# Even layer's mixer: chunk sums by halving, one bank per unit, decay through tanh and exp, key squares summed by ScalarE

### What is the reference?

```python
def rms_norm(x, g):
    return x * rsqrt(mean(x * x, -1) + EPS) * g

def mixer_attn_rglru(h, ...):               # h = rms_norm(x, g), 256 x 1024
    q, k, v, xr, gate = split(h @ w_in)      # five parts of width 512
    q, k = rms_norm(q, q_g), rms_norm(k, k_g)        # 4 heads of 128
    o_a = ...                                # masked attention, 4 heads
    xc = conv_b + sum(xpad[:, j:j + S] * conv_w[j] for j in range(4))
    r = sigmoid(xc @ ga_w + ga_b)            # by blocks of 128
    i = sigmoid(xc @ gx_w + gx_b)
    log_a = -8.0 * r * softplus(-lam)
    a = exp(log_a)
    u = sqrt(-expm1(2.0 * log_a)) * (i * xc)
    hs = scan(a, u)                          # h[t] = a[t] * h[t-1] + u[t]
    y_b = hs * gelu(gate)
    return concat([o_a, y_b]) @ w_out

def memory_xattn(h, mem_n, ...):             # k = rms_norm of 4 heads of 256
    ...
```

### Which lines change?

1. The first four units use the three-matmul form and one PSUM bank each (banks 0 to 3). The ScalarE copies and VectorE sums of halves go; the multiplication by the rows' factor reads PSUM directly.
2. Sums over eight chunks, one strided `tensor_reduce` before, are three contiguous additions of 1024, 512 and 256 elements.
3. With a = exp(-8 r softplus(-lam)), sqrt(1 - a^2) = (1 + a) sqrt(tanh(4 r softplus(-lam))). The kernel before got a from the tanh with reciprocals; now ScalarE computes a with Exp and the root straight from the tanh, and VectorE does one multiplication. GpSimd gets one more small step.
4. For the memory's keys ScalarE sums the squares (`accum_out`, one activation for each head and row tile), in place of one activation and a VectorE reduction.
5. The casts of the identity and the masks to bf16 go from VectorE to ScalarE.

```diff
--- before.py
+++ after.py
@@ -557,24 +557,22 @@
                 pe.wait_ge(*at("lo_half", k // 4))
             pe.wait_ge(*at("xlo", "x0", k))
             for h in range(2):
-                last = wide_tile(bank + h, u, 2 * k + h, b.xT, k, k == 0, k == KC - 1)
+                last = tile(b.pair(bank)[:, h, :], u, 2 * k + h, b.xT, k, k + h == 0, k == KC - 1 and h == 1)
         last.then_inc(*mark("unit", u))
     start_unit(U_XR, 0)
-    up_unit(U_XR + 1, 2)
+    head_unit(U_XR + 1, 1)
     pe.wait_ge(*at("d_ident"))
     stream_sums("x0", 4)
-    pe.wait_ge(*at("sum", "xr", 0))
-    up_unit(U_G, 0)
+    head_unit(U_G, 2)
     spread("x0", 4)
-    pe.wait_ge(*at("sum", "xr", 1))
-    up_unit(U_G + 1, 2)
+    head_unit(U_G + 1, 3)
     pe.wait_ge(*at("factor", "x0"))
 
-    def memory_sums_in_2(k):
+    def memory_sums_in_0(k):
         if k == 4:
-            pe.wait_ge(*at("sum", "gate", 1))
-            memory_sums("mem1", 2)
-    rows_units(U_QK, ((4, 5), (6, 7)), b.xT, 2, 512, 2, memory_sums_in_2)
+            pe.wait_ge(*at("scaled", "xr", 0))
+            memory_sums("mem1", 0)
+    rows_units(U_QK, ((4, 5), (6, 7)), b.xT, 2, 512, 2, memory_sums_in_0)
     pe.wait_ge(*at("ms_m", "mem1"))
     pe.wait_ge(*at("conv", 3))
     pe.wait_ge(*at("d_gates"))
@@ -585,7 +583,7 @@
             last = pe.matmul(ps[:, 2 + ch // 2, HALVES[ch % 2]], gw[:, 4 * g + ch, :], b.quad(2)[:, ch, :], start=True,
                              stop=True)
         last.then_inc(*mark("gmm", g))
-    pe.wait_ge(*at("sum", "gate", 1))
+    pe.wait_ge(*at("scaled", "gate", 1))
     gates(0)
     rows_units(U_V, ((0,), (1,)), b.xT, 1, 512, 4)
     pe.wait_ge(*at("sig", 0))
@@ -1031,6 +1029,17 @@
             act.wait_ge(*at(*ready[t]))
             act.activation(junks[t], srcs[t], ACT.Square).then_inc(*mark("hsq", tag, t))
 
+    def summed_squares(tag, srcs, junks, ready, col, heads):
+
+        n = 512 // heads
+        for t in range(NT):
+            act.wait_ge(*at(*ready[t]))
+            for h in range(heads):
+                c = col + t * heads + h
+                i = act.activation(junks[t][:, h * n:h * n + n], srcs[t][:, h * n:h * n + n], ACT.Square,
+                                   accum_out=b.stat[:, c:c + 1])
+            i.then_inc(*mark("hsq", tag, t))
+
     def exponentials(tag, i, bank, factors=None, sink=None):
         s = i % 2
         src = ps[:, bank, :].rearrange("p (t n) -> p t n", t=NT)
@@ -1144,22 +1153,21 @@
     highs(2)
     act.dma_start(b.tmp[:, 0:3, :], d["masks"].rearrange("p (a n) -> p a n", a=3)).then_inc(*landed("d_masks"))
     act.dma_start(b.pos_i[:, :], d["pos"]).then_inc(*landed("d_pos"))
-    hid15 = b.half(15, 0).rearrange("p (k n) -> p k n", k=2)
-    second_half(U_XR, hid15, 0, "xr", 0)
     highs(3)
     act.wait_ge(*at("d_mem1"))
     for c in range(4):
         memory_high("mem1", raw1, c)
-    second_half(U_XR + 1, hid15, 2, "xr", 1, ("sum", "xr", 0))
     highs(4)
     for c in range(4, KC):
         memory_high("mem1", raw1, c)
     act.wait_ge(*at("sqsum_x0"))
     act.activation(sq1, raw1, ACT.Square).then_inc(*mark("msq", "mem1"))
-    second_half(U_G, hid15, 0, "gate", 0, ("sum", "xr", 1))
     factor("x0", 4)
     highs(5)
-    second_half(U_G + 1, hid15, 2, "gate", 1, ("sum", "gate", 0))
+    act.wait_ge(*at("d_ident"))
+    act.activation(b.ident_b[:, :], b.c("ident"), ACT.Copy)
+    act.wait_ge(*at("d_masks"))
+    act.activation(b.neg_b[:, :, :], b.tmp[:, 0:2, :], ACT.Copy).then_inc(*mark("mask"))
     highs(6)
     highs(7)
     act.wait_ge(*at("lam", "abs"))
@@ -1185,7 +1193,7 @@
     act.wait_ge(*at("decay_rate"))
     act.wait_ge(*at("sig", 0))
     for ch in range(4):
-        th = act.activation(b.quad(3)[:, ch, :], b.quad(3)[:, ch, :], ACT.Tanh, scale=b.rg[:, 6, ch:ch + 1])
+        th = act.activation(b.quad(5)[:, ch, :], b.quad(3)[:, ch, :], ACT.Tanh, scale=b.rg[:, 6, ch:ch + 1])
     th.then_inc(*mark("decay_tanh"))
     highs(11)
     act.wait_ge(*at("unit", U_V + 1))
@@ -1199,16 +1207,19 @@
         act.wait_ge(*at("ctr", "k", t))
         act.activation(b.quad(4)[:, :, t * P:t * P + P], ps[:, 6 + t, :].rearrange("p (k n) -> p k n", k=4),
                        ACT.Copy).then_inc(*mark("kcol", "k", t))
-    act.wait_ge(*at("decay_sq"))
-    act.activation(b.arena[:, 3, :], b.arena[:, 3, :], ACT.Sqrt).then_inc(*mark("decay_root"))
+    act.wait_ge(*at("decay_tanh"))
+    act.activation(b.arena[:, 5, :], b.arena[:, 5, :], ACT.Sqrt).then_inc(*mark("decay_root"))
     highs(13)
+    for ch in range(4):
+        e = act.activation(b.quad(14)[:, ch, :], b.quad(3)[:, ch, :], ACT.Exp, scale=b.rg[:, 7, ch:ch + 1])
+    e.then_inc(*mark("decay_exp"))
 
     def key_squares(l, pair, banks):
         u = U_KEYS[l][pair]
         if pair:
             act.wait_ge(*at("hms", f"xk{l}0", 1))
-        head_squares(f"xk{l}{pair}", [ps[:, banks[t], :] for t in range(NT)], [b.half(15, t) for t in range(NT)],
-                     [("tile0", u + 1), ("unit", u + 1)])
+        summed_squares(f"xk{l}{pair}", [ps[:, banks[t], :] for t in range(NT)], [b.half(15, t) for t in range(NT)],
+                       [("tile0", u + 1), ("unit", u + 1)], 32 + 4 * pair, 2)
     exponentials("at0", 0, 4)
     key_squares(0, 0, (0, 1))
     exponentials("at0", 1, 5)
@@ -1560,29 +1571,38 @@
     def wide_factor(n):
         return b.factor().unsqueeze(1).broadcast_to([P, n, S])
 
-    def scaled(dst, name, j, of):
+    def scaled(dst, name, j, u, bank, of):
         dve.wait_ge(*at("factor", of))
-        dve.wait_ge(*at("sum", name, j))
-        dve.tensor_tensor(dst, dst, wide_factor(2), ALU.mult).then_inc(*mark("scaled", name, j))
+        dve.wait_ge(*at("unit", u))
+        dve.tensor_tensor(dst, b.pair(bank), wide_factor(2), ALU.mult).then_inc(*mark("scaled", name, j))
 
     def memory_low(tag, src, c):
         dve.wait_ge(*at("mhi", tag, c))
         dve.scalar_tensor_tensor(b.memT[:, c, 1, :], src[:, c, :], b.gain(tag)[:, c:c + 1], b.memT[:, c, 0, :].bitcast(F32),
                                  ALU.mult, ALU.subtract).then_inc(*mark("mlo", tag, c))
 
+    def chunk_sum(tag, sq, dst, done):
+
+        dve.tensor_tensor(sq[:, 0:4, :], sq[:, 0:4, :], sq[:, 4:8, :], ALU.add).then_inc(*mark("fold", tag, 0))
+        dve.wait_ge(*at("fold", tag, 0))
+        dve.tensor_tensor(sq[:, 0:2, :], sq[:, 0:2, :], sq[:, 2:4, :], ALU.add).then_inc(*mark("fold", tag, 1))
+        dve.wait_ge(*at("fold", tag, 1))
+        dve.tensor_tensor(dst, sq[:, 0, :], sq[:, 1, :], ALU.add).then_inc(*done)
+
     def memory_squares(tag, sq):
         dve.wait_ge(*at("msq", tag))
-        dve.tensor_reduce(b.acc_m(), sq.rearrange("p k n -> p n k"), AX.X, ALU.add).then_inc(*mark("sqsum_m", tag))
-
-    def head_norms(tag, dsts, srcs, junks, heads, width, col, em, em_ready, gain_row=None, between=None):
+        chunk_sum(tag, sq, b.acc_m(), mark("sqsum_m", tag))
+
+    def head_norms(tag, dsts, srcs, junks, heads, width, col, em, em_ready, gain_row=None, between=None, summed=False):
         def hv(ap):
             return ap.rearrange("p (h c) -> p h c", h=heads)
         dve.wait_ge(*at(*em_ready))
         for t in range(NT):
             ss = b.stat[:, col + t * heads:col + (t + 1) * heads]
             dve.wait_ge(*at("hsq", tag, t))
-            dve.tensor_reduce(ss, hv(junks[t]), AX.X, ALU.add).then_inc(*mark("hsum", tag, t))
-            dve.wait_ge(*at("hsum", tag, t))
+            if not summed:
+                dve.tensor_reduce(ss, hv(junks[t]), AX.X, ALU.add).then_inc(*mark("hsum", tag, t))
+                dve.wait_ge(*at("hsum", tag, t))
             dve.tensor_scalar(ss, ss, 1.0 / width, b.stat[:, em][:, t:t + 1], ALU.mult, ALU.add).then_inc(*mark("hms", tag, t))
         if between:
             between()
@@ -1598,7 +1618,7 @@
 
     def key_rows(l, pair, banks):
         head_norms(f"xk{l}{pair}", [b.k_rows(pair)[:, t, :] for t in range(NT)], [ps[:, banks[t], :] for t in range(NT)],
-                   [b.half(15, t) for t in range(NT)], 2, 256, 32 + 4 * pair, EMM, ("ms_m", "mem1"))
+                   [b.half(15, t) for t in range(NT)], 2, 256, 32 + 4 * pair, EMM, ("ms_m", "mem1"), summed=True)
 
     def largest(tag, i, bank, sink=None):
         nm = b.stat[:, SOFT + 8 * (i % 2):SOFT + 8 * (i % 2) + 2]
@@ -1725,28 +1745,23 @@
     lows(1)
     dve.wait_ge(*at("xsq", 0))
     dve.wait_ge(*at("xsq", 1))
-    dve.tensor_reduce(b.acc(), b.flat2(12).rearrange("p (k n) -> p n k", k=KC), AX.X,
-                      ALU.add).then_inc(*mark("sqsum_x0"))
+    chunk_sum("x0", b.flat2(12).rearrange("p (k n) -> p k n", k=KC), b.acc(), mark("sqsum_x0"))
     lows(2)
     dve.memset(b.xr()[:, :, 0:3], 0.0).then_inc(*mark("pad"))
-    hid15 = b.half(15, 0).rearrange("p (k n) -> p k n", k=2)
     raw1, sq1 = b.raw_mem(None)
     xr_in, gate4 = b.xr()[:, :, 3:259], b.quad(8)
-    halves_sum(xr_in[:, 0:2, :], hid15, 0, "sum", "xr", 0)
     lows(3)
     for c in range(4):
         memory_low("mem1", raw1, c)
```

(35 more changed lines are left out.)

### Where does the old version spend its time?

The page is one execution under the profiler, slowest core; times in us unless marked ns, Lnnn a source line. Parts: engine busy times, 40 slices in busy tenths (PEclk is TensorE's granted clock), DMA queues, the critical chain, the costliest instruction groups (busy, mean ns, idle before and its releaser), DMA issues.

```text
span 1689.7 us, 24298 instructions
## 1 busy us (share of the span) xinstructions
PE 1664.4 (99%) x10144; PEld 1477.7 (87%) x10144; DVE 1225.6 (73%) x1486; ACT 871.5 (52%) x1052; POOL 178.5 (11%) x167
## 2 busy tenths in 40 slices
PE   7999999999999999999999999999999999999998
PEld 6889998888999888888889898888888899898887
DVE  7986477665756777677767977778787668787763
ACT  6556455444545455455544554556555545465552
POOL 0401010011101001200022110003200021010002
PEclk9999999999999999999999999999999999999999
DMA  8444245455434565555554225555555645145551
GB/s 335 152 147 175 101 175 194 181 197 202 159 116 162 188 218 181 204 178 194 204 213 173 100 103 189 182 197 201 185 197 178 244 162 178 47 175 177 197 177 48
DMA packets 41726, 295.15 MB, mean 175 GB/s; under 512 B 4752, under 2 KB 5008, under 8 KB 7056
## 3 DMA queue, kind: packets, MB, share of 16 engines
q1 hardware_dynamic: 39456, 282.61, 46.7%
q10 hardware_dynamic: 2160, 10.98, 1.6%
HBM read 292.52 MB, written 1.05 MB: 174 GB/s over the span
## 4 chain that ended last, share of the span: by engine, by line
PE 90%; DVE 5%; ACT 2%; POOL 1%; issue 1%; DMA 0%; ACTq 0%; POOLq 0%
PE ps L342 38%; PE ps L341 19%; PE ps L330 4%; PE ps L332 4%; PE ps L331 4%; PE ps L339 4%; PE ps L375 2%; PE ps L376 2%; PE ps L377 2%; DVE w_lo L1499 2%; PE ps L340 2%; PE ps L849 2%; PE ps L833 1%; PE ps L499 1%; ACT w_hi L975 1%
## 5 line engine op out<-in xcount | busy, mean ns | idle before, releaser
L1499 DVE TENSOR_TENSOR w_lo<-raw,w_hi 128x2048 fp32r<-128x2048 f32 x268 | 612.0, 2286 | 201.3 <-ACT w_hi L975 197.6
L342 PE MATMUL ps<-xT,w_hi 128*128 128x512 f32 x1736 | 619.3, 396 | 0.0
L975 ACT ACTIVATE w_hi<-raw 128x2048 fp32r<-128x2048 f32 x268 | 509.9, 1904 | 184.4 <-PE ps L342 114.8
L341 PE MATMUL ps<-xT,w_lo 128*128 128x256 f32 x1736 | 484.7, 279 | 0.0
L342 PE MATMUL ps<-hT,w_hi 128*128 128x512 f32 x1147 | 405.2, 397 | 0.0
L342 PEld LDWEIGHTS ps<-xT,w_hi 128*128 128x128 f32 x1736 | 326.3, 188 | 67.4
L341 PEld LDWEIGHTS ps<-xT,w_lo 128*128 128x128 f32 x1736 | 327.8, 189 | 11.3
L341 PE MATMUL ps<-hT,w_lo 128*128 128x256 f32 x1147 | 321.4, 280 | 1.4 <-DVE hT L1689 1.4
L342 PEld LDWEIGHTS ps<-hT,w_hi 128*128 128x128 f32 x1147 | 215.4, 188 | 50.1
L341 PEld LDWEIGHTS ps<-hT,w_lo 128*128 128x128 f32 x1147 | 216.4, 189 | 4.7 <-DVE hT L1689 2.7
L1027 ACT ACTIVATE tmp<-ps 128x512 f32<-128x512 f32 x120 | 72.0, 600 | 254.3 <-PE ps L342 254.3
(11 more groups left out here) (271 smaller groups left out, 2033.9 us busy)
## 6 DMA issues: line engine op xcount, KB each, us to landing
raw<-weights_dram SPq DMA_DIRECT2D x264, 1024.0 KB, 4.8
tmp<-tap_diagonals_dram ACTq DMA_DIRECT2D x2, 1984.0 KB, 8.4
raw<-weights_dram SPq DMA_DIRECT2D x4, 768.0 KB, 4.2
tmp<-mem_dram ACTq DMA_DIRECT2D x2, 1024.0 KB, 6.9
x<-x_in_dram SPq DMA_DIRECT2D x2, 512.0 KB, 5.5
raw<-weights_dram SPq DMA_DIRECT2D x2, 512.0 KB, 6.9
arena<-mem_dram ACTq DMA_DIRECT2D x1, 1024.0 KB, 9.6
arena<-pool_mat_dram ACTq DMA_DIRECT2D x1, 1024.0 KB, 6.2
```

The costliest lines, as they stand in the source:

```text
L341: pe.matmul(ps[:, bank, 0:S], lo, src[:, k, 0, :], start=False, stop=False)
L342: return pe.matmul(ps[:, bank, :].rearrange("p (a n) -> p a n", a=2), hi, src[:, k, :, :], start=False, stop=last)
L975: act.activation(b.hi(u, slice(0, width(u))), b.raw(u, slice(0, width(u))), ACT.Copy).then_inc(*mark("hi", u))
L1499: dve.tensor_tensor(b.lo(u, cs), b.raw(u, cs), b.hi(u, cs).bitcast(F32), ALU.subtract).then_inc(*mark("lo", u))
```

### How fast was the old version?

| what | before |
| --- | --- |
| measured time, median of 3 | 1690.99 us |
| profiled execution, its own time | 1691.0 us |
| span of the profile | 1689.7 us |
| TensorE matmul (PE) | 1664.4 us busy, 99% |
| VectorE (DVE) | 1225.6 us busy, 73% |
| ScalarE (ACT) | 871.5 us busy, 52% |
| GpSimd (POOL) | 178.5 us busy, 11% |
| DMA | 295.15 MB, mean 175 GB/s |
| VectorE from 40 to 50 us, from 80 to 90 us | 9.86 us, 9.93 us busy |
| TensorE from 110 to 120 us | 8.96 us busy |

### What was expected?

TensorE, busy for 99% of the span, was taken to bound the kernel, so only its waits could be won: 1.0 + 0.7 + 1.4 - 0.2 = 2.9 us, forecast 1688.0 us, range 1685.8 to 1689.8 us.

### Did it help?

New time over old: 0.9981, so close to no change.

The changed kernel takes 1688.16 us (median of 19 runs, 1687.29 to 1688.70), against 1691.06 us (19 runs, 1690.90 to 1693.01) for the kernel before: ratio 0.9981, 95% interval 0.9974 to 0.9987. The difference of medians is 2.9 us.

What follows compares the result with a forecast made beforehand.

Steps and rivals of the forecast that it cites:

- the four terms: TensorE's early waits: 1.0 us at the diagonal, 0.7 low part, 1.4 key rows, minus 0.2 last head's probabilities; sum 2.9 us.
- the diagonal comes 1.0 us earlier and TensorE still waits for it: At TensorE's 1.9 us wait for the rows' factor's diagonal: two sums of halves go ahead of the mean; gain 1.0 us.
- the two forms cost about the same: TensorE's matmuls: three of 256 columns cost about what a 512 and a 256 column one do.
- the long GpSimd power behind the mean stays: Between the mean and TensorE's wait for the diagonal: a long GpSimd power and the diagonal, 0.48 us, stay.
- the 0.7 us wait for a low part goes: TensorE's wait for a low part goes because VectorE's list ahead is shorter; gain 0.7 us.
- the 1.4 us wait for the key rows goes: TensorE's key-row wait goes with the 6.56 us reciprocals and the key reductions ahead; gain 1.4 us.
- the 1.0 us wait for the last head's probabilities stays and grows by 0.2 us: TensorE's wait there grows 0.2 us: VectorE takes the scan and, ahead of it, the new multiplication, as long as 1.22 us.
- everything else removed is in slack: Other removed work gains nothing; behind 130 us VectorE and ScalarE wait for TensorE, so a shift persists.
- ScalarE's longer list could make high parts late and the kernel slower: Strongest opposing case: added ScalarE work holds up the scan's chain, 1692.5 us; chance 0.04 of over 0.2% slower.

### Why was the prediction right, and where it was off?

The prediction gave 1688.0 us, a sum of 2.9 us less; 1688.16 us was measured, 2.9 us less than 1691.06 us, which is 0.17% and so just inside the 0.2% that it held the likelier. That the sum came out to 0.2 us is in part luck: read from TensorE's steps in a trace near the median the four terms were 0.75, 0.72, 1.57 and -0.32 us, where the sum had 1.0, 0.7, 1.4 and -0.2 us.

**The main cause, as it was argued and as it was measured.** TensorE is busy for 99% of the span in both kernels, and the change takes 22 us of work off VectorE; only three of TensorE's waits for VectorE near the start pay. With decay, key squares and casts changed alone the kernel took 1688.84 us, 2.15 us less than the 1690.99 us of its batch: there the waits of 1.4 us (for the rows of the memory's keys) and 0.7 us (for the low part of unit 8, the first of the v columns) were gone, and the 1.9 us wait for the diagonal matrix of the rows' factor stood. With one bank per unit and the chunk sums by halving alone it took 1690.40 us, 0.6 us less: there the 1.4 and 0.7 us waits stood and the 1.9 us wait had shrunk to 1.2 us. The two halves hardly overlap, 0.6 + 2.15 = 2.75 us of 2.9 us. Which share of the 0.6 us is the banks' and which the chunk sums', no run shows.

**That the diagonal comes 1.0 us earlier and TensorE still waits for it, a gain of 1.0 us.** Slightly too much. In a trace near the median the mean of squares came 1.07 us earlier (27.02 instead of 28.09 us), but the power behind it took 2.81 instead of 2.60 us; the spread, TensorE's matmul behind the diagonal, came 0.86 us earlier, and one unit later 0.75 us were left: a unit in the three-matmul form took 5.93 us (31.13 to 37.06 us) where the two-matmul form took 5.82 us (31.99 to 37.81 us). That the two forms cost about the same was off by 0.1 us a unit.

**That the long GpSimd power behind the mean stays.** Right near the median and wrong in the fastest execution, for the power is not long by itself. It took 2.60 us before and 2.81 us in a trace of the changed kernel near the median, and 0.70 us in the fastest execution, where it began 0.01 us ahead of VectorE's 2.3 us subtraction of two SBUF tensors instead of behind it; the diagonal then began at 29.33 us instead of 30.24 us. The Trainium skill, "SBUF — State Buffer", section "Who interferes with whom", says that a VectorE instruction with two SBUF inputs contends with a GpSimd instruction that reads SBUF, and that the order of issue decides who blocks. For GpSimd the traces agree, 0.70 against 2.60 to 2.81 us; VectorE lost next to nothing the other way round, as its subtraction took 2.32 us behind the short power and 2.29 us elsewhere. A short power doesn't guarantee an early diagonal: in the trace of the kernel with the decay's new multiplication moved ahead of the first head's maximum it took 0.70 us too, but the low part ahead of the diagonal came later, as its unit's high part did, and the diagonal began at 30.18 us.

**That the 0.7 us wait for a low part goes, as VectorE's list ahead of it is shorter.** Right, and the cause is narrower than was said. With one bank per unit and the chunk sums alone the list was shorter too and the wait stayed at 0.7 us, since TensorE came as much earlier as VectorE did. With the new decay alone it stayed as well. With the new decay and the casts on ScalarE it went, and the time fell to 1689.55 us, 1.57 us less, against 0.6 us less for the decay alone. So it is the two casts, of the identity and the masks, 0.9 us of VectorE's work right ahead of that low part.

**That the 1.4 us wait for the key rows goes with the reciprocals and the key reductions.** Right that it goes, and removing the reciprocals is enough: with the new decay alone that wait is gone. But this doesn't keep the gain: the kernel took 1690.38 us, 0.6 us less, and the wait for the last head's probabilities rose from 1.0 to 1.8 us. With the summed key squares added to the decay and the casts it was 1.4 us. They take 1.4 us of reductions off VectorE on that chain, but only some 0.5 us show, for VectorE then waits 0.68 us there for GpSimd's power and 0.32 us for a high part. The key squares alone were not run.

**That the 1.0 us wait for the last head's probabilities stays and grows by 0.2 us, with the new multiplication in its chain.** Right: it grew to 1.4 us, 0.3 us at that step of TensorE. With the multiplication put where VectorE is idle, ahead of the first head's maximum, that wait was 0.9 us and the kernel took 1687.29 us, 3.7 us less than the kernel before in its batch. Moving 1.2 us won 0.5 us at that wait, for VectorE's next maximum then had to wait 0.74 us for TensorE.

**That everything else removed is in slack.** Right: TensorE's waits behind 150 us are the same in both kernels, although the two sums over a memory's chunks and four more key reductions are cheaper there too.

**That ScalarE's longer list could make high parts late and the kernel slower.** This did not come: ScalarE's work grew by 3.4 us in all, and with the decay, the squares and the casts on it VectorE's chain came 2.1 us earlier.

### What carries over to other kernels?

When one engine bounds the kernel, give each of its waits an owner: the work on the other engine's list between the previous point where the two meet and this one. Work removed ahead of the previous meeting point moves both engines and leaves the wait as it is, as the 0.7 and 1.4 us waits showed when only the first four units and the chunk sums were changed. Then look one wait further down, for a chain that isn't shortened as well gives back what was won (0.8 of 1.4 us with the new decay alone), and try the removal together with its neighbours before it is judged. Don't size a step by the trace of the fastest execution: its spread was 0.7 us earlier than in a trace near the median.

### What did the runs show of the hardware that was not expected?

TensorE's slow stretch at the start ends at another point in each execution. In the first trace of the changed kernel the matmuls of 256 columns start 0.21 us apart, as at 1.2 GHz (256 / 1.2 GHz = 0.213 us), up to 15.34 us, and 0.12 us apart behind it:

```profile
14.91 0.41 PE L332 MATMUL ps<-xT,w_hi 128*128 128x256 f32 x1
15.13 0.39 PE L330 MATMUL ps<-xT,w_hi 128*128 128x256 f32 x1
15.34 0.29 PE L331 MATMUL ps<-xT,w_lo 128*128 128x256 f32 x1
15.47 0.28 PE L332 MATMUL ps<-xT,w_hi 128*128 128x256 f32 x1
```

In the kernel with only the first four units and the chunk sums changed, which has the same matmuls there, it ends before 12.9 us:

```profile
12.46 0.41 PE L332 MATMUL ps<-xT,w_hi 128*128 128x256 f32 x1
12.67 0.35 PE L330 MATMUL ps<-xT,w_hi 128*128 128x256 f32 x1
12.86 0.28 PE L331 MATMUL ps<-xT,w_lo 128*128 128x256 f32 x1
```

Over eight traces it ended between 12.7 and 15.3 us, in either form of the matmuls, though the first matmul always started at 9.8 to 10.0 us. The profile's granted clock reads 1.00 throughout this stretch, so the pitch of the rows is what tells it. The Trainium skill, "TensorE: Matmul & The Clock Gate", section "What's actually happening", says that the point of transition varies by 0.5 us either way, as it depends on where the first matmul falls in a window that runs freely. The traces agree that it varies with the first matmul in the same place, but by 2.6 us from the earliest to the latest; what sets it, no run here shows. In the kernel before the diagonal's wait of 1.9 us swallows this scatter: its spread came at 31.61 to 31.88 us in the four traces with the first four units as before, whose slow stretch ended at 13.3 to 14.8 us. In the changed kernel's trace with 15.34 us TensorE reached the spread at 30.07 us, 0.3 us behind the end of the diagonal (29.80 us, early as GpSimd's power was short), and had no wait left to hide it in.

That wait may have cost more than its length. With the new decay alone, one trace shows the granted clock at 0.50 behind it and a unit of 7.2 instead of 5.8 us. Of the kernel before, 24 of 73 executions took 1691.7 to 1693.0 us and the other 49 1690.8 to 1691.2 us. The three kernels in which the first four units and the chunk sums are as before and later parts are changed have such long executions too: 3 of 11 with the new decay alone, 5 of 11 with the casts added, 1 of 11 with the key squares added as well. The kernels in which the first four units and the chunk sums are changed have none in 52: 11 with these parts alone, 30 of the changed kernel (1687.3 to 1688.7 us), 11 with the multiplication moved. So these two parts, worth 0.6 us by the medians, also end the long executions, and by the means of the 19 executions each the whole change is worth 3.3 us (1691.45 to 1688.11 us). That the long executions come from a fall of the clock behind the 1.9 us wait is argued from their size and from that one trace; no trace of a long execution of the kernel before was taken, and whether it is the shorter wait that ends them or the other form of the matmuls stays open.
